# HGRN2 state recurrence with a second set of chunk buffers, heads taken in pairs

## The diff under test

A second set of the four buffers is laid over parts of `actb` that are unused between the RG-LRU chains and the FFN; its unused halves are set to zero once in each tile. Even heads use the old set, odd heads the new one. The former single step is cut into four: transpose and copies; first half of the chunks; second half with the carry and the cast; output matmuls and the reads of `ob`. All four heads run up to the marker "pre", then heads 0 and 1 alternate up to "post", then heads 2 and 3, then all four take the remaining steps in turn.

```diff
@@ -766,6 +766,8 @@
                 tt(split_last(ms_[:], 4, 128), split_last(sc[:], 4, 128), bcast_mid(m2, 4), ALU.mult,
                    [ksc, "cst"], [kms])
                 yield
+                yield "pre"
+                kdTlo_, kdThi_, Sch_, Sb16_, kKd, kSch, kSb = bsets[hd % 2]
                 tr, kt = TR()
 
                 def emit(e, tr=tr, kc_=kc_):
@@ -775,24 +777,27 @@
                     return ins
                 p.op(PE, emit, [kkc, "cstb"], [kt])
                 unpin(kkc)
-                cp(kdTlo[0:64], tr[0:64, 0:4, :], [kt], ["kdT"])
-                cp(kdThi[64:128], tr[64:128, 0:4, :], [kt], ["kdT"])
-                cp(Sch[:, 0, :], Scar[:, hd, :], [f"Scar.{hd}"], ["Sch"], eng=DVE)
+                cp(kdTlo_[0:64], tr[0:64, 0:4, :], [kt], kKd)
+                cp(kdThi_[64:128], tr[64:128, 0:4, :], [kt], kKd)
+                cp(Sch_[:, 0, :], Scar[:, hd, :], [f"Scar.{hd}"], kSch, eng=DVE)
+                yield
                 for half_t in range(2):
                     kv, kkv = MS()
                     items = []
                     for cq in range(4):
                         cidx = half_t * 4 + cq
                         j, hh = cidx // 2, cidx % 2
-                        items.append((kv[:, cq * 128:(cq + 1) * 128], (kdThi if hh else kdTlo)[:, j, :],
+                        items.append((kv[:, cq * 128:(cq + 1) * 128], (kdThi_ if hh else kdTlo_)[:, j, :],
                                       vtm[:, j, hd * 128:(hd + 1) * 128], True, True))
-                    mm_multi(items, ["kdT"] + [f"vtm.{j}" for j in range(4)], [kkv])
+                    mm_multi(items, kKd + [f"vtm.{j}" for j in range(4)], [kkv])
                     for cq in range(4):
                         cidx = half_t * 4 + cq
-                        stt(Sch[:, cidx + 1, :], Sch[:, cidx, :], sz[:, cidx:cidx + 1], kv[:, cq * 128:(cq + 1) * 128],
-                            ALU.mult, ALU.add, ["Sch", ksz, kkv], ["Sch"])
-                cp(Scar[:, hd, :], Sch[:, 8, :], ["Sch"], [f"Scar.{hd}"], eng=DVE)
-                cp(Sb16[:], Sch[:, 0:8, :], ["Sch"], ["Sb16"], eng=DVE)
+                        stt(Sch_[:, cidx + 1, :], Sch_[:, cidx, :], sz[:, cidx:cidx + 1], kv[:, cq * 128:(cq + 1) * 128],
+                            ALU.mult, ALU.add, kSch + [ksz, kkv], kSch)
+                    if half_t == 1:
+                        cp(Scar[:, hd, :], Sch_[:, 8, :], kSch, [f"Scar.{hd}"], eng=DVE)
+                        cp(Sb16_[:], Sch_[:, 0:8, :], kSch, kSb, eng=DVE)
+                    yield
                 ob, kob = MS()
                 items = []
                 for j in range(4):
@@ -800,16 +805,16 @@
                                   True, False))
                     for hh in range(2):
                         cidx = 2 * j + hh
-                        items.append((ob[:, cidx * 64:(cidx + 1) * 64], Sb16[:, cidx, :], qi[:, cidx * 64:(cidx + 1) * 64],
+                        items.append((ob[:, cidx * 64:(cidx + 1) * 64], Sb16_[:, cidx, :], qi[:, cidx * 64:(cidx + 1) * 64],
                                       False, hh == 1))
-                mm_multi(items, [kms, "Sb16", kqi] + [f"vtm.{j}" for j in range(4)], [kob])
+                mm_multi(items, [kms, kqi] + kSb + [f"vtm.{j}" for j in range(4)], [kob])
                 unpin(kms)
                 unpin(kqi)
                 sq, ksq = T16(pin=True)
                 act(sq[:], ob[:], AF.Square, [kob], [ksq])
                 t1, kt1 = T32(pin=True)
                 act(t1[:, 0:512], ob[:], AF.Copy, [kob, "par"], [kt1], scale=pc("hgn"))
-                yield
+                yield "post"
                 sb_, ksb = MM()
                 mm(sb_[:], [(ones_b, sq[:])], ["cstb", ksq], [ksb])
                 unpin(ksq)
@@ -832,7 +837,28 @@
                     for g in ag:
                         next(g, None)
             run_rr([rp] + ag)
-            run_rr([b_chain(h) for h in range(4)])
+            Sch1 = split_last(actf[:, 0:5, :].rearrange("p a b -> p (a b)")[:, 0:1152], 9, 128)
+            Sb1 = split_last(actb[:, 5:7, :].rearrange("p a b -> p (a b)"), 8, 128)
+            kdlo1 = split_last(actb[:, 7, :], 4, 128)
+            kdhi1 = split_last(actb[:, 16, :], 4, 128)
+            kS1, kB1, kK1 = [f"act.{k}" for k in range(5)], ["act.5", "act.6"], ["act.7", "act.16"]
+            p.op(DVE, lambda e: e.memset(kdlo1[64:128], 0.0), writes=["act.7"])
+            p.op(DVE, lambda e: e.memset(kdhi1[0:64], 0.0), writes=["act.16"])
+            bsets = [(kdTlo, kdThi, Sch, Sb16, ["kdT"], ["Sch"], ["Sb16"]),
+                     (kdlo1, kdhi1, Sch1, Sb1, kK1, kS1, kB1)]
+            bg = [b_chain(h) for h in range(4)]
+            active = list(bg)
+            while active:
+                for g in list(active):
+                    if next(g) == "pre":
+                        active.remove(g)
+            for pair in ((bg[0], bg[1]), (bg[2], bg[3])):
+                active = list(pair)
+                while active:
+                    for g in list(active):
+                        if next(g) == "post":
+                            active.remove(g)
+            run_rr(bg)
 
         def odd_mixer():
             for i in range(2):
```

## What the kernel has to compute

```python
def hgrn2(q, f_logit, v, g, lb, g_norm):
    ...
    b_cum = jnp.cumsum(jnp.log(f).reshape(shp_k), axis=2)
    ...
    scores = jnp.where(causal, scores, 0.0)
    o_intra = jnp.einsum("bnhts,bnshv->bnthv", scores, vf)
    q_in = qf * jnp.exp(b_cum)
    kv = jnp.einsum("bnshd,bnshv->bnhdv", k * jnp.exp(b_last - b_cum), vf)
    decay = jnp.exp(b_last[:, :, 0])

    def step(state, xs):
        d_n, kv_n, q_n = xs
        o_n = jnp.einsum("bthd,bhdv->bthv", q_n, state)
        return d_n[..., None] * state + kv_n, o_n
    ...
    o = (o_intra + jnp.moveaxis(o_inter, 0, 1)).reshape(bsz, t, HG_HEADS, HG_DV)
    o = rms_norm(o, g_norm) * jax.nn.silu(g.astype(jnp.float32))
    return o.reshape(bsz, t, HG_WIDTH)
```

## Baseline

| | |
|---|---|
| time before, median of 2 runs | 8901.5 us (8877.7 to 8925.3) |
| profiled execution, its own time | 8149.17 us |
| its span, slowest core (all cores) | 8147.6 us (8131.8 to 8147.6) |
| mean granted TensorE clock | 0.857 to 0.859 |
| PE busy | 6062.0 us (74%) |
| DVE busy | 4038.7 us (50%) |
| ACT busy | 3139.8 us (39%) |
| chain that ended last | PE 59%, DVE 22%, issue 9%, ACT 7%, DMA 3% |

### Its profile

How to read it: one execution, slowest core, us unless ns; L and a number is a source line. 1 busy time by engine, 2 the same in 40 slices (tenths; PEclk the granted TensorE clock), 3 DMA queues, 4 the chain that set the end, 5 groups by cost and what they waited for, 6 DMA issues and landing times.

```text
span 8147.6 us, 91898 instructions; the slowest of 8 cores (8131.8 to 8147.6 us)
## 1 busy us (share of the span) xinstructions
PE 6062.0 (74%) x28624; PEld 2780.6 (34%) x28624; DVE 4038.7 (50%) x8186; ACT 3139.8 (39%) x5444; POOL 431.4 (5%) x788
## 2 busy tenths in 40 slices
PE   3876778867788676886768867678776787867787
PEld 1333333323333333333333333333333333333333
DVE  3445454554545544455444555445455454554544
ACT  3335243353433433334433434435334243352433
POOL 0000000000000000000000000000000000000000
PEclk8887888878888788898888978889887898878888
DMA  7993332323333223332332422234222332322332
GB/s 161 178 192 123 108 131 105 120 96 109 119 117 135 79 106 113 117 140 83 110 110 106 150 88 105 105 110 150 96 101 104 109 140 96 114 101 105 131 106 86
DMA packets 199406, 947.78 MB, mean 116 GB/s; under 512 B 18576, under 2 KB 66960, under 8 KB 108816
## 3 DMA queue, kind: packets, MB, share of 16 engines
q0 software_dynamic: 153856, 788.71, 30.3%
q1 hardware_dynamic: 45072, 153.18, 5.3%
HBM read 874.85 MB, written 82.84 MB: 118 GB/s over the span
## 4 chain that ended last, share of the span: by engine, by line
PE 59%; DVE 22%; issue 9%; ACT 7%; DMA 3%; DVEq 1%; ACTq 0%; another core or an unknown queue 0%; POOL 0%; POOLq 0%; SPq 0%
PE ps_mm L382 28%; PE ps_mm L390 17%; PE ps_ms L382 10%; DVE sb_t L368 8%; DVE sb_xnT L357 2%; ACT sb_t L354 2%; DVE sb_Sch L368 2%; DVE sb_t L357 2%; PE ps_ms L390 2%; DVE sb_mixo L357 2%; DVE sb_actb L368 2%; PE ps_tr L541 1%; DMA sb_ring<-w_dn 1%; ACT L354 1%; ACT sb_junk L354 1%
## 5 line engine op out<-in xcount | busy, mean ns | idle before, releaser
L382 PE MATMUL ps_mm<-sb_xnT,sb_ring 128*128 128x512 bf16 x9904 | 2287.2, 388 | 180.3 <-DVE sb_xtail L375 61.1
L382 PEld LDWEIGHTS ps_mm<-sb_xnT,sb_ring 128*128 128x128 bf16 x9904 | 973.2, 100 | 1443.0 <-issue 365.3
L390 PE MATMUL ps_mm<-sb_ring,sb_actb 128*128 128x512 bf16 x5632 | 1241.3, 381 | 58.2 <-DVE sb_actb L357 31.4
L382 PE MATMUL ps_ms<-sb_xnT,sb_ring 128*128 128x512 bf16 x4944 | 1160.1, 388 | 76.4 <-DVE sb_xtail L375 30.8
L354 ACT ACTIVATE sb_junk<-sb_H 128x1024 bf16<-128x1024 f32 x256 | 270.5, 1056 | 2216.1 <-DVE sb_H L357 2206.7
L357 DVE TENSOR_TENSOR sb_H<-ps_mm,sb_H 128x512 f32<-128x512 f32 x512 | 349.5, 690 | 1067.4 <-PE ps_mm L390 1002.4
L390 PEld LDWEIGHTS ps_mm<-sb_ring,sb_actb 128*128 128x128 bf16 x5632 | 547.8, 98 | 727.0 <-issue 91.2
L110 POOL DMA_DIRECT2D sb_ring<-wscr x720 | 380.7, 529 | 7151.9 <-PE ps_mm L382 3547.4
L368 DVE SCALAR_TENSOR_TENSOR sb_t<-ps_mm,sb_par,sb_t 128x511 f32<-128x511 f32 (+1 forms) x940 | 705.4, 750 | 103.0 <-DVE sb_t L368 6.7
L382 PEld LDWEIGHTS ps_ms<-sb_xnT,sb_ring 128*128 128x128 bf16 x4944 | 485.8, 99 | 705.6 <-issue 166.2
L382 PE MATMUL ps_mm<-sb_ring,sb_mixo 128*128 128x512 bf16 x1024 | 362.9, 532 | 345.6 <-DVE sb_mixo L357 345.6
(11 more groups left out here) (140 smaller groups left out, 5117.1 us busy)
## 6 DMA issues: line engine op xcount, KB each, us to landing
sb_ring<-wscr POOLq DMA_DIRECT2D x660, 1024.0 KB, 5.2
sb_ring<-wscr POOLq DMA_DIRECT2D x60, 768.0 KB, 4.7
wscr<-sb_ring SPq DMA_DIRECT2D x44, 1024.0 KB, 10.3
out<-sb_t SPq DMA_DIRECT2D x128, 256.0 KB, 4.1
sb_ring<-w_up POOLq DMA_DIRECT2D x22, 1024.0 KB, 28.7
sb_ygb<-x SPq DMA_DIRECT2D x16, 512.0 KB, 4.1
sb_qfb<-x SPq DMA_DIRECT2D x16, 512.0 KB, 3.9
sb_gsb<-x SPq DMA_DIRECT2D x16, 512.0 KB, 4.2
```

The lines of the kernel that those rows point to most:

```text
L382: ins = e.matmul(out_, l, r, start=(i == 0), stop=(i == n - 1))
L390: ins = e.matmul(o, l, r, start=s0, stop=s1)
```

## Measured

Faster: a run takes 1.8% less time than it did.

Over 11 runs the changed kernel takes 8163.46 us in the median (7993.94 to 8878.48); over 10 runs the kernel before now takes 8455.39 us (8150.28 to 8990.73). The ratio of changed to before is 0.982, 95% interval 0.9779 to 0.9861: 1.8% faster. The two medians alone would give 0.965, too much. The spread within one kernel, and the height of the 8901.5 us on which the prediction stood, come from executions in which the cores of a die run at a lower granted clock; the ratio leaves those out. The profiled executions have spans of 8147.6 us before and 7999.5 us after, 148.1 us less, or 1.8%.

The account below looks back on a forecast made before the run. No engine is full; within a pair VectorE sets the pace. 8.9 us less per tile, minus 0.5 for memsets, nets 8.4; 16 tiles give 134 us, 1.65% of 8149, taking 8901.5 to about 8750 us (8690 to 8835).

Parts of the forecast that it names:

- the base: Whole kernel: the timed 8901.5 us, to which the share saved in the profile was applied, giving about 8750 us.
- 1.65%: Whole kernel: share of the profiled 8149 us that 134 us saved over 16 tiles would make.
- 134 us: Whole kernel: saving over 16 tiles from a net 8.4 us per tile, held to lie on the path.
- The idle time paid once per pair: State stretch: the 4.45 us detour is paid once per pair, not per head; 13.45 us per pair against 17.90.
- 4.45 us of detour: One head: time for output matmuls, ScalarE reads and copies and first kv matmuls, with VectorE doing one 0.23 us copy.
- two PSUM banks suffice: Head pairs: two PSUM banks are enough, since each head keeps one.
- VectorE's share of a head: State stretch: a head's updates and cast hold VectorE for 4.50 us, counted twice per pair.
- some 1 us per tile: State updates: possible extra gain because updates of two heads no longer wait for one another.
- the sum had 8.9: State stretch: gain per tile in us before memsets, from 4.45 us less for each pair.
- The memsets: VectorE, busy 20.51 of 22 us there: two added memsets cost 0.5 us in all, estimated by a 0.23 us copy.
- 8.4 us net: Each tile: saving left after the memsets, on the path because everything behind waits for all heads.
- The other side: VectorE's preparation delayed, lower TensorE clock in matmul stages: time unchanged or above, about 8950 us; slower by over 2%: 0.05.

## Review

### Why the prediction was right in its mechanism and wrong in its time

**The main cause.** The change makes the kernel 1.8% faster (ratio 0.982) because two heads now share the stretch of the state recurrence: while VectorE updates one head's state, the other head is in its ScalarE copies and TensorE matmuls. In a profiled tile the stretch fell from 33.93 to 23.43 us; two zeroings of the new buffers cost 1.31 us; over all 16 tiles the stretch gives back 163.9 us and the zeroings take 16.1, and the spans differ by 148.1 (8147.6 to 7999.5). With the second buffer set kept and the heads taken one at a time, the stretch took 539.8 us over the 16 tiles, against 539.1 before, and the kernel 8168.3 us: all of the gain hangs on the order of issue. That this order needs the second set is argued from the code and was not run.

**The step that failed: the base.** The prediction read 1.65% off the rows and applied it to the timed 8901.5 us, to get 8750 us (8690 to 8835). The saving as a share held: 8750 / 8901.5 is 0.983, measured 0.982. The absolute time did not: 8163.46 us in the median. The two runs behind 8901.5 lay 9% above the profiled execution of the same kernel (8149.17 us), and later runs of the kernel before reached down to 8150.28, with a median of 8455.39. The gap stood in the table, and the prediction scaled across it without asking whether the next runs would lie at its upper or its lower end. A range around a base that doubtful should have reached down to 8149 less 134 us, about 8015.

**The idle time paid once per pair: right.** The prediction kept 4.45 us of detour over the other engines once per pair. In the changed kernel pair follows pair after 12.84 us, of which VectorE holds 4157.11 - 4148.71 = 8.40 from first update to last cast; 4.44 is left. The prediction held that two PSUM banks suffice, and they did not hold the pair up: VectorE shows no idle time between the four groups of updates.

**VectorE's share of a head: too large by 0.30 us.** The prediction took 4.50 us a head and named the gain of independent neighbours, "some 1 us per tile", but left it out of its sum. It was 1.04 us: with the two heads overlapped but each head's updates in one piece, pairs followed each other after 13.37 us (predicted 13.45) and the stretch took 24.47 us; alternating in halves made it 12.84 and 23.43. Another 0.16 us comes with whole heads already: in each pair the second head's first update starts 4.42 us behind the first head's, and not 4.50. That makes 10.1 us, which is what the usual 33.53 us of before and 23.42 of after give, where the sum had 8.9. The rest of the 10.50 us in the profiled tile is an idle 0.41 us inside the first head of before, from 4212.41 to 4212.83, in which VectorE waited for nothing that the profile shows. Seven of the 16 tiles of before are longer by about as much, and the average gain is 163.9 / 16 = 10.2 us.

**The memsets: 0.5 us estimated, 1.31 measured in most tiles, 1.0 on average.** The estimate came from a copy of 0.23 us with 128 elements in each partition; a memset here has 512, and is busy 0.48 us. Each also stands behind a gap of 0.16 us. With them taken out of the tile loop, the way to HGRN2's first scan was back at 2.40 us from 3.71, and the span at 7976.9 us, 22.6 lower, of which some 16 can be laid to the memsets. The estimate left out the size and the gaps. The errors (1.3 us a tile too little gain, 0.5 too little cost) partly cancel: 8.4 us net foretold, 9.3 found. That the share of 1.65% came so near the measured 1.8% is in part this luck.

**The other side: it did not come.** The prediction's rival had VectorE's preparation delayed by the memsets and the new order, and a denser stage repaid by a lower clock in the matmul stages. The memsets did delay it by the 16.1 us already counted, but the rest of it, from HGRN2's first scan to the first key copy, took 332.9 us over the 16 tiles, against 334.3. The mean granted clock rose, from 0.857 to 0.864 on the slowest cores. That is the rise to expect if only 148.1 us at 0.50 go: (0.857 x 8147.6 - 0.50 x 148.1) / 7999.5 = 0.864. All that lies outside the state stretch and the two pieces ahead of it took as long as before (7201.2 and 7201.0 us in the mean of the eight cores).

### What to carry to other kernels

Where several independent chains go round the engines in series, and no engine is busy even half of the stretch, issue them in alternation. Here the time per pair was the busiest engine's share of both (8.40 us) plus one round over the others (4.44), and estimates of both can be read off one period of the timeline before. More than two heads at a time were not tried. A second set of buffers brings nothing by itself. If it lies in memory that others overwrite, price its initialisation on the engine that carries the path, by elements and with the gaps around it. When a span comes out as expected, add up the pieces over all iterations all the same: here two spans agreed with their forecasts within 4 us, while the memsets that were to explain 20 us of them came to 16. Before turning a share into a time, compare the timed runs with the profile's own time: where they differ by 9%, forecast the ratio and let the range cover both ends.

### What the runs showed of the hardware

Two updates of VectorE that depend on each other, with a semaphore wait between, start 0.45 us apart; where the next one belongs to the other head, it starts 0.27 us after its predecessor. The chain of waits after shows both, in the first pair (start, us, engine and tile):

```profile
4136.77 0.36 DVE sb_Sch L368
4137.18 0.04 issue
4137.22 0.06 DVE sb_Sch L368
4137.28 0.20 issue
4137.49 0.35 DVE sb_actb L368
```

From 4136.77 to 4137.22 it is 0.45 us, from 4137.22 to 4137.49 it is 0.27; the 0.06 us are only the part of the fourth update that the chain counts. The Trainium skill, "VectorE: DVE Perf Modes", section "The DRAIN you can't avoid", holds that a chain without semaphores gains nothing, but adds that "A next op that is not held starts earlier"; this trace bears out the addition, as the other head's update starts before the 0.36 us of its predecessor are over.

A memset's time goes by its elements in a partition, for bf16 and f32 alike. The lines of the changed kernel show it for the memsets at the program's start (behind the bar: busy us, mean ns of one):

```profile
L470 DVE MEMSET sb_gtail<- 128x88 f32 x1 | 0.1, 132 | 0.0
L467 DVE MEMSET sb_Scar<- 128x512 f32 x1 | 0.5, 485 | 1.2 <-PEq L207 1.2
L472 DVE MEMSET sb_kdTlo<- 128x512 bf16 x1 | 0.5, 485 | 0.1
L471 DVE MEMSET sb_BD<- 128x1024 bf16 x1 | 0.9, 912 | 0.2 <-issue 0.2
```

That is some 0.83 ns for each further element; the two in the tile loop, over 64 partitions with 512 elements, take 485 ns too. For 128 elements, the size of the copy that the forecast went by, an estimate from these rows is 0.17 us.

TensorE ran at a granted 0.50, its 1.2 GHz level, through the state stretch, where it was busy 8.36 of 33.93 us, and was back at full clock only within the projection behind it. With one head at a time it rose once before that, for some 3 us within the 10.58 us between stretch and projection (mean 0.66), and had fallen back to 0.50 when the projection began. That stage of 64 identical matmuls took 16.47 us before, 16.11 after, 15.64 with whole heads in a pair and 16.92 with one head at a time, at mean clocks of 0.85, 0.87, 0.89 and 0.82. So equal code behind an idle stretch differed by up to 1.3 us from kernel to kernel, 20 us if it were so in all 16 tiles (an estimate; between whole heads and alternating halves, all code outside the pieces above did differ by 19.0 us): a change of that size is to be judged in its own stretch, not by the span. The Trainium skill, "TensorE: Matmul & The Clock Gate", section "What's actually happening", says that the throttled state is the default and that activity releases it, and the rows agree with that.
